# Even input projection in two token halves, each pair of row tiles by seven block products of width 264

## The diff under test

The stage gets a function of its own, `project_pairs`. Tokens are worked in two halves of 528, each cut into two quarters of 264. Two row tiles and the two halves of the depth make a 2 by 2 block matrix of weights, and the two depth halves with the two quarters one of activations. A pair of row tiles in a half is a **unit**; it takes seven block products (p = 0 to 6), each 4 depth tiles by three matmuls of 264 columns, in place of eight. The 27th tile is a unit of four plain block products. There are 28 units, 190 products and 2,280 matmuls. Further:

- Weight sums (four a pair unit, 512 elements a partition) are made on GpSimd; sums of x on VectorE for the first half and on GpSimd, in units 3, 4, 5 and 14, for the second. ScalarE now does all the rounding, VectorE the low parts.
- Every operand and the three partial results are in rings: four weights, eleven x operands (four of them over `k.oT`, unused here). Weights are loaded once for each half.
- Results are put together by five VectorE additions from PSUM and two ScalarE copies a unit.
- x is loaded by token half and depth half (`x_loaded[half][a]`), still in four transfers, but in rows of 528 tokens. The first product needs a sum of three of the four blocks of the first half.
- `fetch_rest` is issued first on GpSimd, without its waits, which `finish_rest` does at the end; the page gather goes to SyncE's queue, one or two pages a unit.

```diff
-        self.x_loaded = [nc.alloc_semaphore(f"x_loaded{n}") for n in range(KT // 2)]
+        self.x_loaded = [[nc.alloc_semaphore(f"x_loaded{half}{a}") for a in range(2)] for half in range(2)]
         self.consts, self.copied = nc.alloc_semaphore("consts"), nc.alloc_semaphore("rows_copied")
 
     def fetch_x(self, eng):
-        for n, loaded in enumerate(self.x_loaded):
-            eng.dma_start(self.k.xT[:, 2 * n:2 * n + 2], self.k.d["xT"][:, 2 * n:2 * n + 2]).then_inc(loaded, 16)
-
-    def wait_x(self, eng, n):
-        eng.wait_ge(self.x_loaded[n // 2], 16)
+        for half in range(2):
+            for a in range(2):
+                part = lambda t: t[:, a * KT // 2:(a + 1) * KT // 2, half * T // 2:(half + 1) * T // 2]
+                eng.dma_start(part(self.k.xT), part(self.k.d["xT"])).then_inc(self.x_loaded[half][a], 16)
+
+    def wait_x(self, eng, half, a):
+        eng.wait_ge(self.x_loaded[half][a], 16)
...
         eng.dma_start(k.d["c_s_old"], k.d["c_old"]).then_inc(self.copied, 16)
+
+    def finish_rest(self, eng):
         eng.wait_ge(self.consts, 48)
         eng.wait_ge(self.copied, 32)
...
+    SLOTS, RING, PAIRS = 11, 4, tiles // 2
+    LEAD = RING - 1
+    n_units = PAIRS + tiles % 2
+    units = [(half, i) for half in range(HALVES) for i in range(n_units)]
+    single = lambda u: units[u][1] == PAIRS
+    places = lambda u: (2, 0, 6, 4) if single(u) else tuple(range(PRODUCTS))
+    products = [(u, p) for u in range(len(units)) for p in places(u)]
+    product_at = {up: n for n, up in enumerate(products)}
+    weights = [(u, p) for u in range(len(units)) for p in ((2, 4) if single(u) else range(PRODUCTS))]
...
+        raw = st.sb("raw", [P, 2, 2, KT, P])
+        sums = st.sb("sums", [P, 2, KQ, P])
+        Wh, Wl = st.sb("w_high", [P, RING, KQ, P], F32R), st.sb("w_low", [P, RING, KQ, P], F32R)
+        Xh = st.sb("x_high", [P, SLOTS - 4, KQ, QUART], F32R)
+        Xl = st.sb("x_low", [P, SLOTS - 4, KQ, QUART], F32R)
...
+        second = st.sb("second", [P, KQ, QUART])
+        first_part, shared = st.sb("first_part", [P, QUART]), st.sb("shared", [P, QUART])
+        Y = st.sb("y", [P, 2, 2, HALF])
+        acc = st.ps("acc", [P, 2, 4, 512])
+        A, B, C, D = range(4)
+        bank_of = (C, B, A, D, A, D, C)
...
+        def block(half, a, b):
+            at = half * HALF + b * QUART
+            return src[:, a * KQ:(a + 1) * KQ, at:at + QUART]
+
+        def weight_source(u, p):
+            r = raw[:, u % 2]
+            return {0: sums[:, 0], 1: sums[:, 1], 2: r[:, 0, 0:KQ], 3: r[:, 1, 0:KQ], 4: r[:, 0, KQ:KT], 5: r[:, 1, KQ:KT],
+                    6: sums[:, 1]}[p]
...
+            return {2: block(half, 0, 0), 4: block(half, 1, 0), 6: block(half, 1, 1)}.get(p, x_sum_of(x))
+
+
+        sum_count = lambda half, p: 4 * half + {0: 1, 1: 2, 3: 3, 5: 4}[p]
+        late_sums = {3: 0, 4: 1, 5: 3, n_units: 5}
...
+                out, a, b = x_sum_of(x), block(half, 0, 1), block(half, 0, 0)
...
+                out, a, b = second[:], block(half, 1, 1), x_sum_of(x - 1)
...
+        def round_x(act, x):
+            x_ready(act, x)
+            half, p = divmod(x, PRODUCTS)
+            if p in (2, 4, 6):
+                inputs.wait_x(act, half, 0 if p == 2 else 1)
+            act.activation(x_high_of(x), x_source(x), ACT.Copy).then_inc(x_high, 1)
+
+        def rest_x(dve, x):
+            dve.wait_ge(x_high, x + 1)
+            dve.tensor_tensor(out=x_low_of(x), in0=x_source(x), in1=x_high_of(x).bitcast(F32), op=ALU.subtract).then_inc(x_split, 1)
...
+        spot = {7: 42, 8: 49, 9: 56, 10: 63, 11: x_freed[0], 12: first_of[1] + 1, 13: first_of[1] + 2}
...
+                load(0)
+                load(1)
+                gather.begin(sp, k)
+                for u in range(len(units)):
+                    if u >= 1:
+                        store(u - 1)
+                    if u + 2 < len(units):
+                        load(u + 2)
+                    lo, hi = (DEC_BATCH * N_PAGES * v // (len(units) - 4) for v in (max(u - 3, 0), max(u - 2, 0)))
+                    if u < len(units) - 1 and hi > lo:
+                        gather.some(sp, k, cache, lo, hi)
...
+                fetch(pool)
+                for u in range(len(units)):
+                    if single(u):
+                        continue
+                    r = raw[:, u % 2]
+                    wait_raw(u)
+                    made = 4 * pairs_before(u)
+                    v = u - 1 if not u or not single(u - 1) else u - 2
+                    if u:
+                        pool.wait_ge(w_split, weight_at[v, 0] + 1)
+                    pool.tensor_tensor(out=sums[:, 0], in0=r[:, 1, 0:KQ], in1=r[:, 1, KQ:KT], op=ALU.add).then_inc(w_summed, 1)
+                    pool.wait_ge(w_summed, made + 1)
+                    pool.tensor_tensor(out=r[:, 1, 0:KQ], in0=r[:, 0, 0:KQ], in1=r[:, 1, 0:KQ], op=ALU.subtract).then_inc(w_summed, 1)
+                    if u:
+                        pool.wait_ge(w_split, weight_at[v, 6] + 1)
+                    pool.tensor_tensor(out=sums[:, 1], in0=sums[:, 0], in1=r[:, 0, 0:KQ], op=ALU.subtract).then_inc(w_summed, 1)
+                    pool.wait_ge(w_summed, made + 3)
+                    if u in late_sums:
+                        add_x(pool, 1, late_sums[u])
+                    pool.wait_ge(w_split, weight_at[u, 1] + 1)
+                    pool.tensor_tensor(out=sums[:, 1], in0=r[:, 0, KQ:KT], in1=sums[:, 1], op=ALU.subtract).then_inc(w_summed, 1)
+                inputs.finish_rest(pool)
...
+                for n, (u, p) in enumerate(products):
+                    half, bank = units[u][0], bank_of[p]
+                    g = weight_of(u, p)
+                    pe.wait_ge(w_split, g + 1)
+                    pe.wait_ge(x_split, half * PRODUCTS + p + 1)
...
+                    if p == 4:
+                        pe.wait_ge(copied, u + 1)
+                    elif p == 5:
+                        pe.wait_ge(part_up, pairs + 1)
+                    elif p == 6 and not single(u):
+                        pe.wait_ge(added_up, pairs + 1)
+                    x = half * PRODUCTS + p
+                    for q in range(KQ):
+                        wh, wl = Wh[:, g % RING, q], Wl[:, g % RING, q]
+                        xh, xl = x_high_of(x)[:, q], x_low_of(x)[:, q]
+                        to = acc[:, u % 2, bank, 0:QUART]
+                        pe.matmul(to, wh, xh, start=begins and q == 0, stop=False, skip_group_check=True)
+                        pe.matmul(to, wh, xl, start=False, stop=False, skip_group_check=True)
+                        mm = pe.matmul(to, wl, xh, start=False, stop=q == KQ - 1, skip_group_check=True)
+                    mm.then_inc(product, 1)
...
+                inputs.fetch_x(act)
+                round_x(act, 0)
+                round_w(0)
+                round_x(act, 1)
+                round_w(1)
+                round_x(act, 2)
+                round_w(2)
...
+                        if p == 2:
+                            act.wait_ge(product, n)
+                            if u:
+                                act.wait_ge(shared_up, pairs_before(u))
+                                act.wait_ge(out_first, u)
+                            act.activation(first_part[:], acc[:, u % 2, A, 0:QUART], ACT.Copy).then_inc(copied, 1)
...
+                    while made < len(weights) and (made < RING or freed[made - RING] <= n):
+                        round_w(made)
+                        made += 1
...
+                add_x(dve, 0, 0)
+                add_x(dve, 0, 1)
+                rest_x(dve, 0)
+                rest_w(0)
+                rest_x(dve, 1)
+                rest_w(1)
+                rest_x(dve, 2)
+                rest_w(2)
+                add_x(dve, 0, 3)
...
+                        if p == 2 and not single(u):
+                            dve.wait_ge(product, n)
+                            dve.wait_ge(copied, u + 1)
+                            dve.tensor_tensor(out=shared[:], in0=first_part[:], in1=b[:, B, 0:QUART], op=ALU.add).then_inc(shared_up, 1)
+                        elif p == 3:
+                            dve.wait_ge(product, n)
+                            dve.wait_ge(shared_up, pairs + 1)
+                            if u >= 2:
+                                dve.wait_ge(stored[u % 2], 16 * sum(1 if single(v) else 2 for v in range(u % 2, u - 1, 2)))
+                            dve.tensor_tensor(out=y[:, 1, QUART:HALF], in0=shared[:], in1=b[:, D, 0:QUART], op=ALU.add).then_inc(part_up, 1)
+                            dve.wait_ge(part_up, pairs + 1)
+                            dve.tensor_tensor(out=y[:, 1, QUART:HALF], in0=y[:, 1, QUART:HALF], in1=b[:, C, 0:QUART], op=ALU.add).then_inc(added_up, 1)
...
-                def fetch(pool):
-                    gather.fetch(pool, k, "cache_cmp")
-                    inputs.fetch_rest(pool)
-
```

(27 more changed lines are left out.)

169 lines of the change are left out of this document (added).

## The program it belongs to

```python
def _even_split(proj, pos, lb):
    B, T, _ = proj.shape
    q, kvc, kvs, kvw, gate, bq, bf, bi, bg = _split(proj, EVEN_SIZES)
```

## The kernel as it stood

| | |
|---|---|
| runs | 3305.12, 3306.22, 3309.93 us; median 3306.22 |
| profiled execution | span 3305.4 us; no time besides its span is given for it |
| TensorE busy | 2986.4 us, 90% of the span |
| VectorE / ScalarE / GpSimd busy | 1609.3 / 843.8 / 334.5 us |
| projection stage | first matmul at 10.35 us, last at 323.70, next stage from 327.6 |

### Its profile

One profiled execution on the slowest core, in us unless ns is written; L12 is line 12 of the kernel. 1 busy time (PEld: TensorE's weight loads), 2 busy tenths in 40 slices (PEclk: granted clock), 3 DMA queues, 4 the chain that ended last, 5 costly groups with the idle time before them and its releaser, 6 DMA issues. The chain is left out here.

```text
span 3305.4 us, 48673 instructions
## 1 busy us (share of the span) xinstructions
PE 2986.4 (90%) x19603; PEld 2704.4 (82%) x19603; DVE 1609.3 (49%) x3029; ACT 843.8 (26%) x1559; POOL 334.5 (10%) x306
## 2 busy tenths in 40 slices
PE   8999899978899999999998875768799999999996
PEld 8999466547799999999997863645599999999995
DVE  2111388747465433444346329977365344433445
ACT  2111166632433000000003216735332000000003
POOL 2000200005000000000000543744000000000000
PEclk9999889995799999999999887879899999999998
DMA  6222410022211111111110411410211111111101
GB/s 241 91 100 80 128 52 2 1 81 97 72 60 51 39 65 39 39 39 52 39 39 0 130 68 39 116 47 26 72 45 42 61 39 39 40 51 39 64 13 53
DMA packets 69770, 197.77 MB, mean 60 GB/s; under 512 B 12246, under 2 KB 39030, under 8 KB 60274
## 3 DMA queue, kind: packets, MB, share of 16 engines
q1 hardware_dynamic: 65714, 178.04, 15.6%
q0 software_dynamic: 2848, 11.41, 1.1%
q10 hardware_dynamic: 1008, 5.41, 0.4%
HBM read 163.81 MB, written 35.36 MB: 60 GB/s over the span
## 5 line engine op out<-in xcount | busy, mean ns | idle before, releaser
L163 PE MATMUL f_up<-f_x_high,f_w_first 128*128 128x352 f32 (+2 forms) x1056 | 348.7, 330 | 21.7 <-issue 21.7
L165 PE MATMUL f_up<-f_x_high,f_w_first 128*128 128x352 f32 (+2 forms) x1056 | 345.1, 327 | 0.0
L163 PE MATMUL f_up<-f_x_high,f_w_second 128*128 128x352 f32 (+2 forms) x1056 | 344.4, 326 | 0.0
L164 PE MATMUL f_up<-f_x_low,f_w_first 128*128 128x352 f32 (+2 forms) x1056 | 342.9, 325 | 0.0
L165 PE MATMUL f_up<-f_x_high,f_w_second 128*128 128x352 f32 (+2 forms) x1056 | 342.5, 324 | 0.0
L164 PE MATMUL f_up<-f_x_low,f_w_second 128*128 128x352 f32 (+2 forms) x1056 | 340.3, 322 | 0.0
L163 PE MATMUL f_down<-f_h_high,f_w_high 128*128 128x352 f32 (+2 forms) x960 | 312.8, 326 | 15.5 <-issue 7.3
L164 PE MATMUL f_down<-f_h_low,f_w_high 128*128 128x352 f32 (+2 forms) x960 | 309.2, 322 | 0.0
L165 PE MATMUL f_down<-f_h_high,f_w_low 128*128 128x352 f32 (+2 forms) x960 | 308.8, 322 | 0.0
L882 DVE TENSOR_TENSOR f_gated<-f_silu,f_up 128x352 f32<-128x352 f32 x108 | 56.3, 521 | 516.3 <-PE f_up L165 516.3
L896 DVE TENSOR_TENSOR xT_sb<-xT_sb,f_down 128x352 f32<-128x352 f32 x384 | 198.7, 521 | 160.4 <-PE f_down L165 160.4
(11 more groups left out here) (507 smaller groups left out, 5955.2 us busy)
## 6 DMA issues: line engine op xcount, KB each, us to landing
f_raw<-w SPq DMA_DIRECT2D x44, 1024.0 KB, 4.8
f_raw__2<-w SPq DMA_DIRECT2D x22, 1024.0 KB, 6.8
pe<-pe_y SPq DMA_DIRECT2D x27, 528.0 KB, 2.9
pe_raw<-w_in_e SPq DMA_DIRECT2D x27, 512.0 KB, 3.9
odd_oT<-w_in_o SPq DMA_DIRECT2D x18, 512.0 KB, 3.9
xT_sb<-xT ACTq DMA_DIRECT2D x4, 1056.0 KB, 11.1
po<-po_y SPq DMA_DIRECT2D x8, 528.0 KB, 2.9
pages_kv<-cache_cmp POOLq DMA_DIRECT2D x32, 128.0 KB, 2.5
```

Source lines behind the costliest of these rows:

```text
L163: pe.matmul(out, wh, xh, start=n == 0, stop=False)
L164: pe.matmul(out, wh, xl, start=False, stop=False)
L165: return pe.matmul(out, wl, xh, start=False, stop=n == depth - 1)
```

## Measured

Change in run time: +0.47%.

The changed kernel took 3322.5 us (median of 4 runs, 3318.1 to 3326.0) against 3307.0 for the kernel before on the same chip (4 runs, 3305.1 to 3309.9): a ratio of 1.0047, 95% interval 1.0032 to 1.0061. That is 15.5 us slower, where 11.2 were forecast. The profiled executions have spans of 3321.7 and 3305.4 us, 16.3 apart.

A forecast was written before the change was run, and what follows sets the result against it. TensorE was taken to bound the projection. First unit's end 56.2 plus 270.1 of matmuls gave 326.3; with 3, 6 and 0.2, 335.5 against 324.0; less 0.3 for the tail, +11.2 on 3306.2: 3317.4 us, range 3296 to 3331.

The forecast's parts named there:

- One sign named as showing it wrong: In steady units, idle time at each unit's end that VectorE's `w_low` ends would make the forecast wrong.
- The copy holds x: At the start, the early copy delays x's first token half: `x_loaded01` complete near 33.9 us, against 13.4 without it.
- The first product: At the start, the first product begins at 38.2 us, 4.3 after x's first half at 33.9.
- The chain to the first unit's end: First unit: a 19.3 us chain on VectorE lets product 5 start at 53.2 us; the unit ends at 56.2.
- The pace: Projection matmuls of 264 columns take 123 ns: 2,280 cost 280.4 us in place of 308.9, 28.5 less.
- The rival of 128 to 133 ns: Matmuls of 264 columns at 128 to 133 ns: 11 to 23 us more, 3329 to 3340 us; chance 0.09.
- the one of 111 to 112.5: Floor of 111 to 112.5 ns holds at 264 columns: 24 us less, 3293 us; chance 0.04.
- Sums of x and VectorE's slowing: Units 3 to 9: GpSimd's sums of x and VectorE's low parts of x cost 6 us, between 0 and 14.
- GpSimd's sums block VectorE: Steady units: VectorE fully blocked, 12.0 us of a 10.33 us unit, about 3355 us; chance 0.07.
- The border: Between the halves, product 5 needs a late GpSimd sum, 8.6 us against 7.4: 3 us, between 0 and 6.
- The clock: In the stage's sum, 0.2 us was added for the first matmuls.
- the two faster rivals: Copy doesn't hold x: 3296.9 us, chance 0.12; floor of 111 to 112.5 ns: 3293, chance 0.04; given together as 0.15.

The follow-up runs named there:

- the experiment: Changed kernel with constants and both copies issued whole by GpSimd at the head of unit 2 in place of ahead of unit 0: 3316.9 us, ratio 1.003.
- in pieces: Changed kernel with the 4,064 KB copy cut into eight, one at the head of each of units 3 to 10, constants and small copy at unit 2: 3302.3 us.
- small sums: Changed kernel with GpSimd's four weight sums of a unit cut to one column in 128, waits kept: 3305.6 us, ratio 0.9997.
- the four-chunk one: Kernel before with the projection alone in four chunks of 264 tokens in place of three of 352: 3311.2 us, ratio 1.0013.
- the worst program: Kernel with the copy in eight pieces plus early ScalarE table load, VectorE's third x sum moved up and 110 matmuls on zeros before the first product: 3312.0 us.
- 128 matmuls on zeros: Kernel with the copy in eight pieces, early function table and third x sum moved up, with 128 matmuls on zeros in place of 110: 3296.5 us, ratio 0.9964.

## Afterwards

### Why the prediction was right, and where its terms were not

The time fell in the range, on the forecast side, and the largest term, the copy ahead of x, was as forecast. That the sum came within 5 us is in part luck: it left out 8 us given back and some 7 lost behind the projection, and the stage itself came 6 us later than forecast. One sign named as showing it wrong did appear in part: TensorE stood idle for VectorE's `w_low`, not in each unit, but 5 times between 80 and 160 us (3.0 us in all), and the low parts took 1.13 us on average and not near 0.7.

- **The copy holds x**: right, closely. `x_loaded01` complete at 33.9 forecast, 34.01 measured; without the copy 13.4 forecast, 13.96 in the experiment. What the copy would cost later in this kernel was not in the forecast. In the kernel before it cost one short stall at 81 us (2.3 us); whole at unit 2 of the changed kernel it costs 16 us of the stage (337.8 against 321.5 in pieces), 13 by the ratios.
- **The first product**: 38.2 forecast, 39.67 measured. The sum left out ScalarE's table load, 1.28 us, which before stood at 3.08 us, under the wait for x, and now starts at 35.35, behind VectorE's second sum. Nor does the data ask for all of that wait. Product 0 reads two blocks of x and not three (product 1 reads three), and ScalarE's first rounding reads a sum that is ready at 28.05 us. It waits for the second one by a line of `x_ready`:

```python
            if p == 0:
                eng.wait_ge(x_summed, sum_count(half, 1))
```

Only VectorE's low part has to come after the second sum, since it overwrites the first sum, which the second reads. The table load and the rounding, 2.5 us in which VectorE stood idle, are on the path by this wait; no run removes it.

- **The chain to the first unit's end**: 56.2 forecast, 59.8 measured, 3.6 more: the 1.3 of the table, and the rest because GpSimd works meanwhile (a sum of 1,056 took 2.34 us at 44.16 where 1.26 was put in). With small sums the unit took 18.0 us from its first matmul, as forecast, in place of 20.1.
- **The pace**: 123 ns forecast, 121.2 measured, 4 us less. The rival of 128 to 133 ns and the one of 111 to 112.5 fell, by the changed kernel and by the four-chunk one. The estimate of 112.5 ns from the formula in the Trainium skill ("TensorE: Matmul & The Clock Gate", "Back-to-back issue gap"), which the page gives for a matmul by itself and not for a stream with weight loads, is 9 ns below what both traces show.
- **Sums of x and VectorE's slowing**: 6 us forecast; between 80 and 160 us 17 gaps of 6.5 us in all and 1.9 of slower matmuls behind them, 8.3. The size is near, the step beneath it was not: I put 0.3 us for each sum, 1.2 a unit, on VectorE. The 180 low parts average 1.13 us in place of 0.69, so it is 3.1 a unit and VectorE has 10.0 us; the stretch from 215 us on has it busy 97.43 of 105 us, 9.5 in a unit of 10.2. The rival "GpSimd's sums block VectorE" was closer in mechanism than my row of 352 elements made it; it failed on its own sum, 12.0 us a unit, more than VectorE was found to have. How much of TensorE's loss is this slowing and how much is late sums stays open, as said above.
- **Which part is slowed** the trace tells: of 186 low parts in the stage the 81 that overlap no GpSimd work took 0.684 us on average, the 38 that overlap 1.0 to 1.4 us of it 1.60. Additions with one operand in PSUM stay at 0.42 to 0.43. The Trainium skill ("SBUF — State Buffer", "Who interferes with whom") has a VectorE instruction contend with GpSimd when both its inputs are in SBUF, and not with one there; the trace agrees with that split.
- **The border**: 3 us forecast, 7.5 measured (6.0 of gaps and 1.6 of slow clock). The step that failed had GpSimd's sum of x late; but all its sums of that unit stood behind a weight load, for which it waited 12.35 us, and nothing in my sum had asked which buffer the short unit keeps.
- **The clock**: 0.2 us forecast for the first matmuls. Some 50 matmuls lay near 220 ns apart, not 121, in three rows: 21 at the start, 16 behind TensorE's wait in the first unit, where the granted clock is 0.66 from 50.5 to 54 us, and 14 behind the wait of 3.44 us at the border, where it is 0.53. That is the lower level of 1.2 GHz, and costs 5 us. Behind each shorter gap one single spacing was as long, at a granted clock of 1.00; these make some 2 us more.
- **The stage**: 335.5 forecast, 341.9 measured: +3.6 −3.9 +2.3 +4.5 −0.2.
- **The rest of the kernel**: forecast zero. The profiled run gained 8.0 us there, where gaps in the first feed-forward stage vanished, and lost some 7 elsewhere. About 2 to 3 of these lie in compression, where TensorE waits 2.5 us for a load of the projection's result (`nsap_q<-pe`) that it did not wait for before; the rest stays open. Were those 8 us not given back, the time would have been near 3330.
- **The chances**: the two faster rivals add up to 0.16, not 0.15; and the eight matmuls of 128 columns in the earlier trace rows are 111 ns apart only if the last one's own duration is taken off the 1.06 us.

What seven products in place of eight bring is 32.6 us of matmuls (2,280 × 0.1212 against 1,944 × 0.1589). The stage ended 17.3 later, so 50 us went against them. If the parts add up, which no run with both edits tests, they are 20 to the copy ahead of x (341.6 against 321.5), 16 to GpSimd's sums with what hangs on them (341.6 against 325.2), and the other 14 to the later start (19.6 against 10.35 us even without the copy) and the first unit's gaps.

### What to carry to other kernels

Before a bulk copy is moved to an idle queue, ask how large its packets are and who shares the engines: whole it cost 20 us ahead of x and 16 in the steady part, in eight pieces nothing that showed. When an engine is loaded from 17 to over 90%, cost its instructions beside their new neighbour, not alone. And when a kernel's time moves by 5 to 15 us, compare the stages that were not edited: TensorE's gaps put down to "issue" came and went here with its program, and the DMA view's "instruction" packets told the stages with them from those without.

### What the runs showed that I had not expected

- TensorE lost about 2.7 us every 144 us of a feed-forward stage, 5.1 in the worst program, or nothing, with the same code of the stage; three times a stage make 0, 8 or 15 us.
- 128 matmuls on zeros, with none of the gap that 110 leave ahead of the first product, brought TensorE to it at the upper clock (its spacings are 121 ns from the start), but the wait of 3.37 us in the first unit let it fall again (some 16 matmuls 220 ns apart behind it). With 128 of them the time was that of the kernel without (3296.5 and 3297.2 us).
- A piece of 508 KB of the copy landed in 4.4 us, and weight loads beside four of them in 4.2.
